# Router on the transposed residual stream, pair-wise choice of two experts, expert order first

## The edit

The router no longer works on the modulated, transposed tokens. The raw stream is transposed half a tile at a time, right after the next group of the output projection, and copied by ScalarE. VectorE multiplies the router's weights by the scale columns (gain included) once a layer and for each stream, and sums weights times shift to one number for each expert (TensorE adds over partitions); the logits are then product times inverse root plus that number. The modulated rows are still made for the experts. The best two are chosen as the largest of 24 sums of two experts (4 groups of 6 couples), the first couple winning a tie; the flags of both experts and of the first and second are read off the couple. The order of the 14 experts is computed right after their ranks, before the places of the rows.

```diff
+        xT0 = QR[:, 4 * D:5 * D].rearrange("p (k n) -> p k n", k=KD)
+        wrg = QR[:, 5 * D:5 * D + 2 * KD * NE].rearrange("p (s k e) -> p s k e", s=2, k=KD)
+        r_shift = QR[:, 5 * D + 2 * KD * NE:5 * D + 2 * KD * NE + 2 * NE].rearrange("p (s e) -> p s e", s=2)
+        r_part = QR[:, 5 * D + 288:5 * D + 320].rearrange("p (s e) -> p s e", s=2)
+        col2 = QR[:, 5 * D + 320:5 * D + 320 + 4 * KD].rearrange("p (s a k) -> p s a k", s=2, a=2)
+        col2_rows = QR[0:4 * KD, D:D + P]
...
+                    if j == FIRST + 5:
+                        for i in range(2, 6):
+                            last = stored(l, FIRST + i)
+                            eng.wait_ge(mod_store[last % 4], 16 * (last // 4 + 1))
+                        for strm in range(2):
+                            dma(col2_rows[2 * KD * strm:2 * KD * (strm + 1)],
+                                mod_d[l, strm, 3 * D:5 * D].rearrange("(r p) -> r p", p=P)).then_inc(col2_in, 16)
...
+                def copy_raw(t, half):
+
+                    n = 2 * (before(queries, l) + t) + half
+                    eng.wait_ge(xr_tr, n + 1)
+                    src = bank[4 + 2 * (t % 2) + half][:, :].rearrange("p (k q) -> p k q", k=4)
+                    dst = HT[:, :, P * (t - 1):P * t] if t else xT0
+                    act(dst[:, 4 * half:4 * half + 4], src, ACT.Copy).then_inc(xr_copied, 1)
+
                 for t in range(nq):
+                    copy_raw(t, 0)
                     eng.wait_ge(x_att, before(out_jobs, l) + 2 * (t + 1))
                     norm_root(t, junk[1])
-                    if t:
-                        copy_h(NT * (2 * l + 1) + t - 1, t - 1)
-                copy_h(NT * (2 * l + 1) + nq - 1, nq - 1)
-                eng.wait_ge(router_mm, l + 1)
-                act(r_sc[:, 0:nq].rearrange("p t e -> p (t e)"), bank[3][:, 0:nq * NE], ACT.Sigmoid)\
+                    copy_raw(t, 1)
+                eng.wait_ge(logit_ready, l + 1)
+                act(r_sc[:, 0:nq].rearrange("p t e -> p (t e)"), r_sc[:, 0:nq].rearrange("p t e -> p (t e)"), ACT.Sigmoid)\
                     .then_inc(score_ready, 1)
...
+                eng.wait_ge(col2_tr, l + 1)
+                link(eng.tensor_copy(col2.rearrange("p s a k -> p (s a k)"), bank[3][:, 0:4 * KD]))
+                for strm in range(2):
+                    wide = [P, KD, NE]
+                    shift, scale = (col2[:, strm, a].unsqueeze(2).broadcast_to(wide) for a in range(2))
+                    made = xT0[:, strm, 0:KD * NE].rearrange("p (k e) -> p k e", k=KD)
+                    tt(wrg[:, strm], wr[:, :, :], scale, ALU.mult).then_inc(wrg_ready, 1)
+                    link(tt(made, wr[:, :, :], shift, ALU.mult))
+                    ins = eng.tensor_reduce(r_part[:, strm], made.rearrange("p k e -> p e k"), AX, ALU.add)
+                ins.then_inc(shift_part, 1)
+                eng.wait_ge(shift_mm, l + 1)
+                link(eng.tensor_copy(r_shift.rearrange("p s e -> p (s e)"), bank[3][:, 4 * KD:4 * KD + 2 * NE]))
...
+                for t in range(nq):
+                    last = t == nq - 1
+                    if t == 0 or last:
+                        eng.wait_ge(router_mm, 2 * l + 1 + last)
+                    src = bank[2 * nq % 3][:, 0:NE] if last else bank[3][:, NE * t:NE * t + NE]
+                    ins = stt(sc[:, t], src, rstd[:, t:t + 1], r_shift[:, t // NLAT], ALU.mult, ALU.add)
+                ins.then_inc(logit_ready, 1)
...
-                gs, gk, m, m2 = r_g[:, 0:nq], r_gk[:, 0:nq], r_m[:, 0:nq], r_n[:, 0:nq]
-                link(eng.tensor_reduce(gs.rearrange("p t g -> p (t g)"), pr, AX, ALU.max))
-                link(eng.tensor_reduce(m, gs, AX, ALU.max))
-                link(tt(gs, gs, bc(m, NG), ALU.is_equal))
-                link(tt(gk, gs, rank4, ALU.mult))
-                link(eng.tensor_reduce(m, gk, AX, ALU.max))
-                link(tt(gs, gk, bc(m, NG), ALU.is_equal))
-                link(ts(gk, gs, -1.0, -NEG, ALU.add, ALU.mult))
-
-                def per_group(v):
-                    return v.rearrange("p t g -> p (t g)").unsqueeze(2).broadcast_to([P, nq * NG, NG])
-
-                link(tt(g4, g4, per_group(gs), ALU.mult))
-                link(tt(g4, g4, per_group(gk), ALU.add))
-                for k, o in enumerate((o1, o2)):
-                    link(eng.tensor_reduce(m, sel, AX, ALU.max))
-                    link(tt(o, sel, bc(m, NE), ALU.is_equal))
-                    link(tt(key, o, rank, ALU.mult))
-                    link(eng.tensor_reduce(m, key, AX, ALU.max))
-                    link(tt(o, key, bc(m, NE), ALU.is_equal))
-                    if k == 0:
-                        link(stt(sel, o, 2 * NEG, sel, ALU.mult, ALU.add))
-                link(tt(key, o1, o2, ALU.add))
-                eng.tensor_copy(selh[:, 0:nq], key).then_inc(sel_ready, 1)
+
+                def groups(v):
+                    return v.rearrange("p t (g e) -> p (t g) e", g=NG)
+
+                def tiles(v):
+                    return v.rearrange("p (t g) k -> p t (g k)", t=nq)
+
+                g4, pr, pk = groups(sel), r_pair[:, 0:nq * NG], r_pk[:, 0:nq * NG]
+
+                def other(v, i, k):
+                    return v[:, :, i:i + 1].broadcast_to([P, nq * NG, k])
+
+                tt(pr[:, :, 0:3], g4[:, :, 1:4], other(g4, 0, 3), ALU.add)
+                tt(pr[:, :, 3:5], g4[:, :, 2:4], other(g4, 1, 2), ALU.add)
+                link(tt(pr[:, :, 5:6], g4[:, :, 2:3], g4[:, :, 3:4], ALU.add))
+                link(eng.tensor_reduce(m, tiles(pr), AX, ALU.max))
+                link(tt(tiles(pk), tiles(pr), bc(m, NG * 6), ALU.is_equal))
+                link(stt(tiles(pk), tab[:, T_IOTA:T_IOTA + NG * 6].unsqueeze(1).broadcast_to([P, nq, NG * 6]), -float(P),
+                         tiles(pk), ALU.add, ALU.mult))
+                link(eng.tensor_reduce(m, tiles(pk), AX, ALU.min))
+                link(tt(tiles(pk), tiles(pk), bc(m, NG * 6), ALU.is_equal))
+                both, half_key, sent = groups(key), groups(o2), groups(selh[:, 0:nq])
+                tt(half_key[:, :, 0:1], pk[:, :, 0:1], pk[:, :, 1:2], ALU.add)
+                tt(half_key[:, :, 1:3], pk[:, :, 0:2], other(pk, 3, 2), ALU.add)
+                link(tt(half_key[:, :, 3:4], pk[:, :, 2:3], pk[:, :, 4:5], ALU.add))
+                tt(sent[:, :, 0:2], half_key[:, :, 0:2], pk[:, :, 2:5:2], ALU.add)
+                tt(sent[:, :, 2:4], half_key[:, :, 2:4], other(pk, 5, 2), ALU.add).then_inc(sel_ready, 1)
+                eng.wait_ge(sel_ready, l + 1)
+                link(eng.tensor_copy(key, selh[:, 0:nq]))
+                first_of, second_of = groups(o1), groups(o2)
+                eng.tensor_copy(first_of[:, :, 0:1], both[:, :, 0:1])
+                tt(first_of[:, :, 1:2], pk[:, :, 3:4], pk[:, :, 4:5], ALU.add)
+                eng.tensor_copy(first_of[:, :, 2:3], pk[:, :, 5:6])
+                ts(first_of[:, :, 3:4], pk[:, :, 0:1], 0.0, None, ALU.mult)
+                ts(second_of[:, :, 0:1], pk[:, :, 0:1], 0.0, None, ALU.mult)
+                eng.tensor_copy(second_of[:, :, 1:2], pk[:, :, 0:1])
+                tt(second_of[:, :, 2:3], pk[:, :, 1:2], pk[:, :, 3:4], ALU.add)
+                eng.tensor_copy(second_of[:, :, 3:4], both[:, :, 3:4])
...
+                    fixes = [(r_fix[:, i, 2:NE], rows) for i, rows in enumerate((-HALF, CAP))]
+                    for i, rank_at in enumerate((HEAVY[l] - 1, NE - 4)):
+                        ts(fixes[i][0], rank_of, float(rank_at), float(fixes[i][1]), ALU.is_equal, ALU.mult)
+                    link(ts(row, rank_of, 2.0 * CAP, 2.0 * CAP, ALU.mult, ALU.add))
+                    link(stt(row, r_light[:, 2:NE], -float((2 * HEAVY[l] - 1) * CAP), row, ALU.mult, ALU.add))
+                    link(stt(row, fixes[0][0], float(CAP // HALF), row, ALU.mult, ALU.add))
+                    link(tt(row, row, fixes[1][0], ALU.add))
...
+                    link(ts(row, rank_of, float(CAP), None, ALU.mult))
+                    link(stt(row, later, float(CAP), row, ALU.mult, ALU.add))
+                    for i, q in enumerate(SECOND_FULL):
+                        link(stt(row, top[i], float(CAP * (q - i)), row, ALU.mult, ALU.add))
+                taken = sel[:, 0, 2:NE]
+                link(tt(more, row.unsqueeze(1).broadcast_to(square), ebase[:, 2:NE].unsqueeze(2).broadcast_to(square),
+                        ALU.is_equal))
+                link(tt(more, more, ebase[:, 2:NE].unsqueeze(1).broadcast_to(square), ALU.mult))
+                link(eng.tensor_reduce(taken, more, AX, ALU.add))
+                ts(order[:, 2:NE], taken, 1.0 / CAP, None, ALU.mult).then_inc(order_ready, 1)
...
-                link(tt(more, r_row[:, 2:NE].unsqueeze(1).broadcast_to(square),
-                        ebase[:, 2:NE].unsqueeze(2).broadcast_to(square), ALU.is_equal))
-                link(tt(more, more, ebase[:, 2:NE].unsqueeze(1).broadcast_to(square), ALU.mult))
```

(121 more changed lines are left out.)

## The program it belongs to

```python
def _route(hf, w_router, router_bias):
    scores = jax.nn.sigmoid((hf @ w_router).astype(jnp.float32))
    sel = scores + router_bias.astype(jnp.float32)
    grouped = sel.reshape(-1, N_GROUPS, EXPERTS_PER_GROUP)          # 4 groups of 4
    group_score = lax.top_k(grouped, TOP_K)[0].sum(-1)              # best two of a group
    best = jnp.argmax(group_score, axis=-1)
    in_group = (jnp.arange(N_EXPERTS) // EXPERTS_PER_GROUP)[None, :] == best[:, None]
    _, idx = lax.top_k(jnp.where(in_group, sel, NEG_INF), TOP_K)
    w = jnp.take_along_axis(scores, idx, axis=-1)
    w = w / jnp.sum(w, axis=-1, keepdims=True)
    return jnp.sum(jax.nn.one_hot(idx, N_EXPERTS, dtype=jnp.float32) * w[..., None], axis=1)

# each of 2 layers, for 256 latent tokens x (and 256 context tokens ctx in the first layer)
x = x + g1 * _merge((o_a, o_b, o_n), gate_l, w_branch[l], w_out[l])   # gated branches @ w_out
# norm2, sh2, sc2: gain, shift and scale; _modulate = rmsnorm(x) * gain * (1 + scale) + shift
x = x + g2 * _moe(_modulate(x, norm2[l], sh2, sc2), w_router, router_bias, w_e_gate[l], w_e_up[l], w_e_down[l])
```

## Where the time went without the edit

| | |
|---|---|
| median of 3 runs | 1715.84 us (1713.4 to 1723.33) |
| profiled execution, its own time | 1713.11 us |
| its span | 1711.4 us |
| TensorE (PE) busy | 1587.4 us, 93% of the span |
| VectorE (DVE) busy | 668.9 us, 39% |
| ScalarE (ACT) busy | 340.2 us, 20% |
| chain that ended last, by engine | PE 77%, SyncE's DMA queue (SPq) 7%, DMA 7%, DVE 6% |

### Its profile

One profiled execution on the slowest core, in us unless ns is written; L12 is line 12 of the kernel. 1 busy time (PEld: TensorE's weight loads), 2 busy tenths in 40 slices (PEclk: granted clock), 3 DMA queues, 4 the chain that ended last, 5 costly groups with the idle time before them and its releaser, 6 DMA issues.

```text
span 1711.4 us, 16323 instructions
## 1 busy us (share of the span) xinstructions
PE 1587.4 (93%) x6122; PEld 749.2 (44%) x6122; DVE 668.9 (39%) x1566; ACT 340.2 (20%) x781; POOL 121.9 (7%) x198
## 2 busy tenths in 40 slices
PE   5999999999999998899999959999999979987994
PEld 2444455544444445644444324446544454332331
DVE  2430079866777633301011175118766142110113
ACT  1210088810000021001100022028600011000001
POOL 1000000100000010200001020000200001100101
PEclk9999999999999998999999989999999979998997
DMA  9812141125535463789999994233198739999994
GB/s 342 266 50 98 49 176 47 39 66 150 184 143 197 147 233 111 259 313 377 393 392 392 371 359 123 95 109 136 41 327 310 270 148 330 387 378 390 384 373 170
DMA packets 176559, 390.34 MB, mean 228 GB/s; under 512 B 23664, under 2 KB 27840, under 8 KB 176264
## 3 DMA queue, kind: packets, MB, share of 16 engines
q1 hardware_dynamic: 160416, 327.17, 53.9%
q0 software_dynamic: 15056, 59.73, 9.2%
q10 hardware_dynamic: 1008, 2.38, 0.4%
HBM read 367.43 MB, written 34.14 MB: 235 GB/s over the span
## 4 chain that ended last, share of the span: by engine, by line
PE 77%; SPq 7%; DMA 7%; DVE 6%; issue 1%; ACT 1%; POOL 0%; DVEq 0%; POOLq 0%; ACTq 0%
PE bank L1735 17%; PE bank L1838 14%; PE bank L1842 7%; SPq L535 5%; PE bank L1881 5%; PE bank L1958 5%; PE bank L1988 4%; PE bank L1965 4%; PE bank L1972 4%; PE bank L1791 3%; PE bank L1801 2%; PE bank L1772 2%; DMA ring_sb<-w_e_down 2%; PE bank L1629 2%; SPq L525 2%; PE bank L1994 2%
## 5 line engine op out<-in xcount | busy, mean ns | idle before, releaser
L1735 PE MATMUL bank<-ring_sb,HT_sb 128*128 128x512 f32 x672 | 296.2, 595 | 3.4 <-ACT HT_sb L796 2.5
L1838 PE MATMUL bank<-ring_sb,HT_sb 128*128 128x512 f32 x544 | 240.6, 595 | 0.0
L1735 PEld LDWEIGHTS bank<-ring_sb,HT_sb 128*128 128x128 f32 x672 | 125.3, 191 | 151.2 <-issue 149.6
L1838 PEld LDWEIGHTS bank<-ring_sb,HT_sb 128*128 128x128 f32 x544 | 102.1, 190 | 135.9 <-issue 135.9
L1842 PE MATMUL bank<-ring_sb,QR_sb 128*128 128x512 f32 x288 | 129.5, 592 | 0.0
L1972 PE MATMUL bank<-ring_sb,HT_sb 128*64 128x512 f32 x480 | 109.0, 608 | 6.2 <-DMA ring_sb<-w_e_up 6.2
L1988 PE MATMUL bank<-ring_sb,QR_sb 128*128 128x512 f32 x208 | 96.3, 618 | 6.4 <-DMA ring_sb<-w_e_down 6.4
L1994 PE MATMUL bank<-ring_sb,QR_sb 128*64 128x512 f32 x304 | 76.9, 652 | 19.7 <-DMA ring_sb<-w_e_down 17.2
L922 ACT ACTIVATE WK_sb<-bank 128x512 f32<-128x512 f32 x36 | 21.5, 597 | 348.6 <-PE bank L1838 348.5
L1958 PE MATMUL bank<-ring_sb,HT_sb 128*128 128x512 f32 x192 | 85.4, 598 | 3.2 <-ACT HT_sb L949 3.2
L1842 PEld LDWEIGHTS bank<-ring_sb,QR_sb 128*128 128x128 f32 x288 | 54.7, 190 | 68.9 <-issue 68.9
(11 more groups left out here) (303 smaller groups left out, 1696.0 us busy)
## 6 DMA issues: line engine op xcount, KB each, us to landing
ring_sb<-w_e_down SPq DMA_DIRECT2D x32, 2048.0 KB, 18.3
ring_sb<-w_e_gate SPq DMA_DIRECT2D x27, 2048.0 KB, 17.8
ring_sb<-w_e_up SPq DMA_DIRECT2D x27, 2048.0 KB, 20.3
ring_sb<-w_mod SPq DMA_DIRECT2D x24, 2048.0 KB, 9.4
ring_sb<-w_in SPq DMA_DIRECT2D x22, 2048.0 KB, 14.3
ring_sb<-w_branch SPq DMA_DIRECT2D x8, 1024.0 KB, 10.5
ring_sb<-w_out SPq DMA_DIRECT2D x4, 2048.0 KB, 10.3
y_d<-KR_sb POOLq DMA_DIRECT2D x13, 512.0 KB, 7.1
```

The lines of the kernel that those rows point to most:

```text
L1735: ins = mm(bank[j % 4][:, :], HT[:, k, P * t:P * t + P], WR[slot][:, k], start=(k == 0), stop=(k == KD - 1))
L1838: ins = mm(bank[i % 2][:, :], HT[:, k, P * t:P * t + P], WR[wg][:, k], start=(k == 0), stop=(k == KD - 1))
```

## Expected

No engine is full; a chain from the last projection matmul through TensorE, ScalarE and VectorE to the first expert's rows sets the end. Savings 4 + 9 + 2 = 15 us give 1701 us, range 1692 to 1710.

## On the chip

The kernel now needs 0.69% less time.

The changed kernel takes 1703.80 us (median of 4 runs, 1702.2 to 1705.15) against 1717.13 us for the kernel before (4 runs, 1713.4 to 1723.33): 13.3 us less. The recorded ratio is 0.9931, 95% interval 0.9912 to 0.9950 (the quotient of the two medians is 0.9922). That is 0.7% faster, and the time is inside the range of 1692 to 1710 us. The profiled execution took 1705.15 us, its span is 1703.5 us.

A forecast was written before the change was run, and what follows sets the result against it.

The forecast's parts named there:

- Layer 2's chain: Last projection matmul to first expert, layer 2: projection grows about 1 us, tail 14.4 to 6, selection saves 2; 9 saved.
- Layer 1's chain: Same chain in layer 1: projection grows 3 us, tail 12.8 to 8, 2 saved; selection saves 2; 4 in all.
- The selection, 26 instructions to 14 at 0.24 us: Choice of two experts on VectorE: fewer small instructions save 2.8 us, 0.8 returned before the picks; 2 saved per layer.
- The order's lead: Layer 2's weight loads: first load needing the order issues 4 us after the sums, not 8.9; most lost, 2 saved.
- The strongest way to the other side: Projection stalls 2 us after each of 12 matmul groups, 24 us less 15 saved: 1725 us; slower by over 0.5%: 0.04.

## Looking back

### Why the prediction was right, and where its terms were off

**The main cause.** The time that the change took out lay in a chain of dependent steps through TensorE, ScalarE and VectorE between the last projection matmul and the first expert. The change shortens that chain, and nearly all of what it takes out arrives at the end: from the first projection matmul to the gather of expert 0's rows, layer 2 takes 39.33 us instead of 48.45 (9.1 us less), layer 1 73.35 to 74.33 instead of 77.17 (2.8 to 3.8 less), 12.0 to 12.9 us together. The kernel went from 1717.13 to 1703.80 us, 13.3 us less (ratio 0.9931); timed again, from 1712.29 to 1702.27 us, 10.0 us less (ratio 0.9941). The tests on the chip size the parts: with the old router 1708.95 us (0.44% given back), with the old choice of experts 1706.15 us (0.26% given back), with the old place of the order 1700.95 us (nothing given back).

**Layer 2's chain, forecast 9 us: right in size, and in part for another reason.** The projection was said to grow by 1 us and grew by 1.3 (27.48 to 28.78); the tail behind it was to fall from 14.4 to 6 and fell to 6.32; the selection was to gain 2 and gained 2.4 (6.03 to 3.65 us up to the picks). The prediction took root, modulated rows, transposes and some router products out of the tail. Root is still in it, and the modulated rows, which VectorE made beside a router product before (1389.40 to 1391.95), now stand in the chain. What left the chain is what came behind the root: two router products, the transposes between them and ScalarE's copy, from 1390.28 to 1400.26 us, 10.0 us with the gaps. Both router products still follow the last projection matmul, but they need no modulated rows now, so TensorE makes them beside ScalarE's root and VectorE's rows (1387.56 to 1391.86) and the chain no longer runs through them.

**Layer 1's chain, forecast 4 us: near, with two errors that cancel in part.** The router was to save 2 us and the selection 2. The projection grew by 3.1 us (56.68 to 59.80), as said; the tail was to shrink from 12.8 to 8 us and measured 9.61 in one profile and 8.65 in the other, so the router saved 0.1 to 1.1 us and the selection 2.8 (6.94 to 4.17 us). That the sum came near is luck to that extent. Only one of the four router products moved between the projection's matmuls (656.43, 1.69 us); the other three still follow the last one, and TensorE is busy all through that tail (9.00 of 9.00 us from 672.4 us on). Its length hangs on the granted clock: the same 32 router matmuls took 4.42 us at 0.76 in one profile and 3.48 us at 0.98 in the other. The gather that follows took 9.26 to 9.94 us instead of 8.78, because TensorE's granted clock was lower in it (0.79 and 0.73 against 0.84), and gave some of it back.

**The selection, 26 instructions to 14 at 0.24 us: right.** Putting the old choice back cost 4.5 us by the ratios and 5.0 us in the two stages, forecast 4 for both layers. The Trainium skill, "VectorE: DVE Perf Modes", section "The TRN2 errata — SBUF-src ops pay a fixed extra latency per instruction", gives a float32 tensor_tensor addition of N elements (N + 151)/0.96 ns and calls it exact at 512 and 2048 elements. Carried on to 64 and 32 elements, that formula gives an estimate of 224 and 191 ns. The trace comes near it: 0.24 and 0.20 us. In the trace, additions of 64 elements take 0.24 us in layer 1 and of 32 elements 0.20 us in layer 2, so half the elements save a sixth of the time, and the number of dependent instructions is most of the price.

**The order's lead, forecast 2 us: the step that failed.** The prediction said that most of the lead is lost because later loads wait for TensorE to free their slots, and still counted 2 us. It is all lost. The early order alone on the old kernel measured 1711.84 against 1712.29 us, a ratio of 0.9996 (0.9981 to 1.0011), and the changed kernel with the order put back was no slower (1700.95 us, ratio 0.9925 against 0.9931). These times alone leave some room; the stage leaves none: from layer 2's first expert matmul to the end it is 297.4 and 297.6 us with the order at its old place and 297.6 to 298.6 us at its new one. The first load that the order releases came 3.5 us earlier against TensorE's first expert matmul; the fifth, the first that waits for a slot, came 7.32 us after that matmul with either order. In the first 63.1 us of the experts TensorE is busy for 62.58 us in both kernels, so that stretch is as long, and the extra lead shows only as lower traffic in it. In the kernel before:

```profile
1413.96:1477.06 63.10, 62.58 (x224) 28.79 (x225) 11.78 (x37) 5.37 (x9) 7.77 (x11) 1.00 1.01 362
```

and in the changed kernel (both lines: stretch, its length, busy us and count of PE, PEld, DVE, ACT and POOL, granted clock, DMA share, GB/s):

```profile
1404.90:1468.00 63.10, 62.58 (x224) 28.79 (x225) 11.63 (x37) 5.38 (x9) 8.05 (x11) 1.00 1.00 354
```

Only after it does the weight stream bind: from there to 1600 us it moves 384 GB/s before and 382 GB/s as changed, and TensorE is busy for 102.5 of 122.9 us and 110.5 of 132.0 us. By then the loads are issued where TensorE freed their slots. So layer 2's experts are bound by the stream and yet take the shift of TensorE's chain whole, because TensorE's progress releases the loads.

**The strongest way to the other side: did not come.** It was that the projection stalls for 2 us after each of its 12 groups of matmuls, 24 us in all, because the transposes wait for the residual addition and VectorE must first build the scaled router weights. The chain of waits has nothing but matmuls and transposes in the projection of either layer; in layer 1, 4.5 us of transposes and one router product stand between its groups, and no wait. In layer 1 VectorE stood idle at that point anyway. The timeline of VectorE before (the bracket gives the idle time ahead and what ended it):

```profile
622.84 0.70 DVE L1321 TENSOR_TENSOR bank<-bank,KR_sb 128x512 f32<-128x512 f32 x1 [15.71 <-DMA KR_sb<-mod_d]
```

and after, in the second profile:

```profile
611.10 0.29 DVE L1344 TENSOR_TENSOR QR_sb<-wr_sb,QR_sb 128x128 f32<-128x128 f32 x1
...
623.23 0.70 DVE L1358 TENSOR_TENSOR bank<-bank,KR_sb 128x512 f32<-128x512 f32 x1 [5.03 <-DMA KR_sb<-mod_d]
```

Before, it waited 15.71 us for the output gate; after, the scaled router weights are made in that hole, at 0.2 to 0.4 us an instruction, and it still waits for the same load.

### What to carry to other kernels

Where a chain of small dependent steps lies between two full stages, count its steps and take out of it what needs no late result. Here the raw transposes went between the matmuls ahead, and the router products, with root and shift applied to 16 logits instead of 1024 columns, went beside the root and the modulated rows; it paid at nearly one for one. A transfer made ready earlier is worth nothing while the ones behind it wait for the consumer to free their slots: look at the first load that waits for a slot (here the fifth), not at the first load. To see whether a stage passes a shift on, measure its length from its first instruction to the end in several kernels; a constant length means that it does.

### What the runs showed of the hardware

The same 48 router matmuls of layer 1 took 5.27, 6.72 and 7.31 us in three traces of the old router (granted clock 1.00, 0.76 and 0.70), and the same 64 matmuls of expert 0's gather 8.78 to 10.32 us, against 7.16 us for expert 1's. The clock falls in the router's matmuls or right behind them, ahead of the wait for the selection. In the old router with the new choice of experts (columns as above):

```profile
667.27:670.00 2.73, 2.73 (x28) 2.73 (x26) 1.15 (x3) 2.07 (x5) 0.00 (x0) 1.00 0.85 263
670.00:674.58 4.58, 4.58 (x24) 4.58 (x24) 2.11 (x2) 0.34 (x1) 1.58 (x3) 0.52 0.98 392
```

Both stretches lie in those 48 matmuls, and TensorE is busy for all of both; the clock is 1.00 in the first and 0.52 in the second. It fell while the profile shows TensorE busy. The second profile of the changed kernel: the last 16 router matmuls, the wait for the selection, the gather of expert 0 and that of expert 1:

```profile
675.38:678.62 3.24, 3.23 (x17) 3.12 (x15) 1.34 (x4) 1.88 (x2) 1.59 (x3) 0.50 0.92 370
679.20:684.10 4.90, 0.54 (x14) 0.45 (x14) 4.52 (x28) 0.00 (x0) 0.00 (x0) 0.50 0.65 215
684.12:693.40 9.28, 9.24 (x64) 9.05 (x64) 8.22 (x39) 0.00 (x0) 0.59 (x1) 0.79 0.01 3
708.50:715.70 7.20, 7.20 (x67) 7.20 (x66) 0.69 (x1) 0.00 (x0) 0.00 (x0) 1.00 1.04 404
```

The granted clock is 0.50, that is 1.2 GHz, already in the router matmuls (3.24 us, where the same number took 1.69 us between the projection's matmuls). It stays there through the wait, in which TensorE is busy 0.54 of 4.90 us, and the gather begins there. The gather's mean is 0.79 in this trace (9.26 us), 0.84 in the kernel before (8.78 us) and 0.70 with the early order alone (10.32 us), so the low clock costs it some 1.6 to 3.2 us (8.78 and 10.32 against 7.16). Shortening the wait from 7.66 to 4.90 us did not raise the clock; it was at 0.50 throughout both. What would keep it up was not tried. The Trainium skill, "TensorE: Matmul & The Clock Gate", section "What's actually happening", has the idle clock at 1.2 GHz. The level of these rows agrees; but by the profile TensorE was not idle when the clock fell.

In layer 2 the new tail is no longer TensorE's: its chain runs through ScalarE's root (1.16 us), then VectorE's modulated rows (1.30 us at 1390.49 and the addition behind it), and the logits at 1392.95 queue behind them on VectorE; TensorE's last router product ended at 1391.86. Whether the logits could go first was not tried.
